# Who makes the low parts of the query, key, value and Fourier weights: VectorE in place of GpSimd

**Profiler page.** How to read it: one execution, slowest core, us unless ns; L and a number is a source line. 1 busy time by engine, 2 the same in 40 slices (tenths; PEclk the granted TensorE clock), 3 DMA queues, 4 the chain that set the end, 5 groups by cost and what they waited for, 6 DMA issues and landing times.

```text
span 1013.9 us, 13509 instructions
## 1 busy us (share of the span) xinstructions
PE 952.4 (94%) x5353; PEld 713.6 (70%) x5353; DVE 614.7 (61%) x821; ACT 422.1 (42%) x612; POOL 164.9 (16%) x101
## 2 busy tenths in 40 slices
PE   4999999989999999998999989998998999999996
PEld 4997777878999999987988746766776334333332
DVE  4568778786766777757558627786557232333333
ACT  4645953654544434336533425555323221212112
POOL 5001000000000000000758944454000000000000
PEclk9999999999999999999999999999997999999998
DMA  9745788544568777775645842223695799999992
GB/s 334 258 145 179 257 302 322 178 158 165 177 247 296 274 279 273 251 248 166 215 165 197 292 163 71 103 84 135 230 370 249 282 421 420 420 420 420 421 418 96
DMA packets 79873, 255.99 MB, mean 252 GB/s; under 512 B 4503, under 2 KB 8350, under 8 KB 66366
## 3 DMA queue, kind: packets, MB, share of 16 engines
q1 hardware_dynamic: 77200, 248.59, 66.0%
q0 software_dynamic: 1632, 5.04, 1.6%
q10 hardware_dynamic: 974, 1.45, 0.4%
HBM read 254.01 MB, written 1.05 MB: 252 GB/s over the span
## 4 chain that ended last, share of the span: by engine, by line
PE 77%; DVE 11%; DMA 4%; ACT 3%; issue 3%; POOL 2%; ACTq 0%; POOLq 0%; DVEq 0%
PE gemm_ps L1264 11%; PE gemm_ps L825 7%; PE gemm_ps L827 7%; PE gemm_ps L826 7%; PE gemm_ps L829 7%; PE gemm_ps L831 7%; PE gemm_ps L830 7%; PE gemm_ps L1310 6%; PE mix_ps L825 2%; PE mix_ps L826 2%; PE mix_ps L827 2%; DVE w_lo L486 2%; POOL w_lo L486 2%; DMA ring<-in_w_in_dram 2%; PE mix_ps L1320 1%
## 5 line engine op out<-in xcount | busy, mean ns | idle before, releaser
L480 ACT ACTIVATE w_hi<-ring 128x1024 fp32r<-128x1024 f32 (+2 forms) x222 | 227.1, 1034 | 244.5 <-PE gemm_ps L831 93.8
L486 DVE TENSOR_TENSOR w_lo<-ring,w_hi 128x1024 fp32r<-128x1024 f32 (+2 forms) x174 | 203.0, 1186 | 110.0 <-ACT w_hi L480 109.1
L829 PE MATMUL gemm_ps<-acts,w_hi 128*128 128x256 f32 x640 | 185.8, 290 | 7.7 <-DVE acts L1864 3.0
L825 PE MATMUL gemm_ps<-w_hi,acts 128*128 128x512 f32 (+2 forms) x448 | 175.4, 391 | 12.0 <-DVE w_lo L486 4.0
L830 PE MATMUL gemm_ps<-acts,w_hi 128*128 128x256 f32 x640 | 183.0, 286 | 0.0
L831 PE MATMUL gemm_ps<-acts,w_lo 128*128 128x256 f32 x640 | 183.0, 286 | 0.0
L827 PE MATMUL gemm_ps<-w_hi,acts 128*128 128x512 f32 (+2 forms) x448 | 170.2, 380 | 0.0
L826 PE MATMUL gemm_ps<-w_lo,acts 128*128 128x512 f32 (+2 forms) x448 | 169.9, 379 | 0.0
L486 POOL TENSOR_TENSOR w_lo<-ring,w_hi 128x1024 fp32r<-128x1024 f32 x48 | 128.9, 2704 | 82.8 <-ACT w_hi L480 82.7
L829 PEld LDWEIGHTS gemm_ps<-acts,w_hi 128*128 128x128 f32 x640 | 124.9, 195 | 10.1 <-issue 5.8
L830 PEld LDWEIGHTS gemm_ps<-acts,w_hi 128*128 128x128 f32 x640 | 125.0, 195 | 1.5 <-issue 1.2
(11 more groups left out here) (361 smaller groups left out, 1297.8 us busy)
## 6 DMA issues: line engine op xcount, KB each, us to landing
ring<-in_w_in_dram SPq DMA_DIRECT2D x56, 1024.0 KB, 6.1
ring<-in_w_mod_dram SPq DMA_DIRECT2D x32, 1024.0 KB, 5.4
ring<-in_w_ffn_in_dram SPq DMA_DIRECT2D x20, 1024.0 KB, 6.9
late_ring<-in_w_exp_down_dram SPq DMA_DIRECT2D x20, 1024.0 KB, 14.1
late_ring<-in_w_exp_gate_dram SPq DMA_DIRECT2D x18, 1024.0 KB, 14.0
late_ring<-in_w_exp_up_dram SPq DMA_DIRECT2D x18, 1024.0 KB, 11.9
ring<-in_w_ffn_out_dram SPq DMA_DIRECT2D x11, 1024.0 KB, 5.6
ring<-in_w_exp_up_dram SPq DMA_DIRECT2D x9, 1024.0 KB, 13.4
```

The costliest lines, as they stand in the source:

```text
L480: nc.scalar.activation(part(w_hi, u), raw_unit(u), ACT.Copy).then_inc(hi_made, 1)
L486: eng.tensor_tensor(part(w_lo, u), raw_unit(u), part(w_hi, u), ALU.subtract).then_inc(lo_made[unit["maker"]], 1)
L825: mm(dst, xh, wh, start=a_, stop=False, skip_group_check=True)
L829: mm(dst, wh, xh, start=a_, stop=False, skip_group_check=True)
```

**Starting point.**

- median of 3 runs: 1013.52 us (1013.13 to 1015.2)
- the profiled execution: 1015.71 us, span 1013.9 us
- busy: TensorE, VectorE, ScalarE, GpSimd: 952.4, 614.7, 422.1, 164.9 us
- low parts by VectorE, 174: 203.0 us, 1186 ns each
- low parts by GpSimd, 48: 128.9 us, 2704 ns each
- stretch 494 to 517 us: TensorE, VectorE, GpSimd busy: 23.00, 5.98, 21.88 us
- stretch 530 to 534 us: TensorE busy: 1.84 us
- stretch 534 to 540 us: granted clock of TensorE: 0.72

**Task.**

```python
def split_proj(p):
    b, n = p.shape[:2]
    q = p[..., Q_OFF:K_OFF].reshape(b, n, N_HEADS, 2, HEAD_DIM_2)
    k = p[..., K_OFF:V_OFF].reshape(b, n, N_HEADS, 2, HEAD_DIM_2)
    v = p[..., V_OFF:F_OFF].reshape(b, n, N_HEADS, 2 * HEAD_DIM_2)
    f = p[..., F_OFF:GA_OFF]
    ...
# in second_block:
    sh1, sc1, g1, sh2, sc2, g2 = [m[:, None, :] for m in jnp.split(jax.nn.silu(c) @ w_mod[l] + b_mod[l], 6, axis=-1)]
    ...
    h_l = modulate(rmsnorm(x_lat, norm1_g[l]), sh1, sc1)
    q_l, k_l, v_l, f_l, ga_l, gf_l = split_proj(h_l @ w_in[l])
    q_l = axial_rope(q_l, ang_row, ang_col)
    k_l = axial_rope(k_l, ang_row, ang_col)
    k_all = jnp.concatenate([k_c, k_l], axis=1)
    v_all = jnp.concatenate([v_c, v_l], axis=1)
    heads_l = blocked_latent_attention(q_l, k_all, v_all, lam)
```

**Change tried.** The 28 units of q, k, v and f get VectorE as their maker, and VectorE's program gets places for them: both q chunks ahead of the rotations, each with one set of modulation dots behind it, the k units and three v units between the rotations, and the rest after them. Two of the sets of dots that stood among the rotations move ahead of them. GpSimd keeps the other 20 units.

```diff
-        maker = None if not split else "dve" if name in ("in", "gate", "branch", "out1", "kc", "vc", "ffn_g", "ffn_u", "ffn_o", "ao_a", "ao_b", "out2_a", "out2_b") else "pool"
+        maker = None if not split else "dve" if name in ("in", "gate", "branch", "out1", "kc", "vc", "ffn_g", "ffn_u", "ffn_o", "ao_a", "ao_b", "out2_a", "out2_b", "q", "k", "v", "f") else "pool"
@@
             cols("x3", 0, TF, scale=lambda k: modT[:, 1, k, 0:1], shift=lambda k: modT[:, 0, k, 0:1])
 
 
+            lo_to("q", 0, -1)
+            mod_dots(1)
+            lo_to("q", 1, -1)
+            mod_dots(1)
+            ahead = [("k", 0, 0), ("k", 0, 0), ("k", 0, 3), ("k", 0, 3), ("k", 1, 2), ("k", 1, 3), ("v", 0, 2), ("v", 0, 2)]
             for j in range(8):
-                if j in (0, 2, 4, 6):
+                lo_to(*ahead[j])
+                if j in (4, 6):
                     mod_dots(1)
@@
             V_.nop().then_inc(sem("kv_ready"), 4)
-            mod_dots(3)
+            lo_to("v", 0, -1)
+            mod_dots(1)
+            lo_to("v", 1, -1)
+            mod_dots(1)
+            lo_to("f", 0, -1)
+            mod_dots(1)
```

**Predicted.** TensorE was taken to bound the query, key, value and Fourier products. Gains of 5.9 us less 3.3 of new waits make 2.6, plus perhaps 0.4 from less sharing: 1010.5 us expected, range 1007.5 to 1014.0.

**Outcome.** About level: a run takes 0.48% less time than it did.

| | before | after |
|---|---|---|
| median of 5 runs | 1013.58 us (1013.13 to 1015.2) | 1009.66 us (1007.15 to 1012.23) |
| ratio after to before | | 0.9952, 95% interval 0.9933 to 0.9972 |
| span of the profiled execution | 1013.9 us | 1007.6 us |
| low parts by VectorE | 174, 203.0 us | 202, 236.0 us |
| low parts by GpSimd | 48, 128.9 us | 20, 52.5 us |

What follows compares the result with a forecast made beforehand.

Steps and rivals of the forecast that it cites:

- The key piece comes some 12 us earlier: At the third key piece: moving its modulation piece ahead of the rotations brings it some 12 us earlier.
- a wait of 2.3 us and about 1.6 us of slow matmuls go: At the key products: TensorE's 2.3 us wait and 18 matmuls at 0.21 instead of 0.12 us go, about 3.9 us gained.
- Of the 2.4 us of waits at the value and Fourier products about 2 go: At the value and Fourier products: GpSimd's low parts hold TensorE back 2.4 us, of which about 2 is removed.
- the last value unit adds 0.5: At the last value unit: its low part stands behind rotation 7 on VectorE, a loss of about 0.5 us.
- The second key unit waits 2.3 us for VectorE: At the second key unit: its low part stands behind rotations 0 and 1, so TensorE waits about 2.3 us.
- The late start of the query products costs 0.5 us: At the first query unit: a late start of TensorE's products costs 0.5 us.
- VectorE no longer shares with GpSimd, perhaps 0.4 us: At the rotations: VectorE stops sharing its time with GpSimd, whose overlap stretches them, a gain of perhaps 0.4 us.
- The sum, 3.0 us, which reaches the end: Over the whole kernel: 5.9 less 3.3 is 2.6 us, plus perhaps 0.4, and the gain should reach the end.
- The way to the other side: At three places with new waits: TensorE's clock drops, costing 7 to 8 us, time 1015.7; slower had chance 0.14.

**Why the prediction came true, and which of its steps were off.**

The main cause. The changed kernel takes 1009.66 us against 1013.58, ratio 0.9952 (0.9933 to 0.9972), because weight pieces reach TensorE on time in the query, key, value and Fourier products: that stretch went from 98.9 to 95.5 us in the traces. It needs both parts of the change. Slots of the weight ring are freed by VectorE's dot products, so whatever makes VectorE late makes a piece late. Moving one set of dots ahead of the rotations frees the slot of a key piece sooner; taking the low parts from GpSimd keeps VectorE fast enough for the later ones. With the dots moved alone the ratio was 1.0014 and the stretch 103.7 us; with the maker changed alone 1.0007 and 101.6 us. Neither alone gains anything.

What GpSimd does to VectorE was measured by itself. Twenty-eight extra subtractions on GpSimd that no instruction waits for made the changed kernel slower by 3.9%: 1048.62 us is a ratio of 1.0338 to the kernel before, and the changed kernel stands at 0.9952 to the same. VectorE's low parts took 2304 instead of 1222 ns. How much of the gain is due to that and how much to the shorter low part itself (1.2 instead of 2.7 us) is open: no run leaves the low parts slow and VectorE undisturbed.

What each part of the forecast was worth can be read at instructions that both traces have, by the lead of the changed kernel at each:

| up to the start of | before, us | after, us | lead | forecast for the part | measured |
|---|---|---|---|---|---|
| the first scaled column | 488.10 | 486.80 | 1.30 | | |
| the first rotation's product, behind the queries | 516.76 | 515.90 | 0.86 | -0.5 | -0.44 |
| the fourth rotation's, behind the second key unit | 525.08 | 525.71 | -0.63 | -2.3 | -1.49 |
| the fifth rotation's, behind the late key piece | 538.56 | 535.20 | 3.36 | +3.9 | +3.99 |
| the last Fourier copy, behind the values | 586.96 | 582.32 | 4.64 | +1.5 | +1.28 |

- **The key piece comes some 12 us earlier, and a wait of 2.3 us and about 1.6 us of slow matmuls go.** Right. The transfer was issued at 510.11 instead of 524.77 us, the wait at that unit is gone, and the granted clock behind it is 1.00 instead of 0.72. The 1.6 had been counted as 18 matmuls at 0.21 us; 14 had that price, and the first one took 0.52. Together with them the unit took 4.6 us where 24 matmuls at 0.12 take 2.9.
- **Of the 2.4 us of waits at the value and Fourier products about 2 go, and the last value unit adds 0.5.** As waits this was too hopeful: it leaves 0.9, and 1.6 was measured. The fourth value unit stands behind the last rotation, and the first unit of the second value chunk behind that unit and one set of dots (made at 558.96 us, used at 560.24), and the prediction had priced the first of these two only. As time it was nearly right, 1.28 of 1.5, because a wait costs more than its length: the first matmul behind one takes 0.47 us here instead of 0.23, and four waits became two.
- **The second key unit waits 2.3 us for VectorE.** The place was right, the size was not: 1.3 us. VectorE's side was as forecast: its low part was ready 5.6 us after the rotated products, against 5.5. TensorE's side was misread. The chain shows the small rotation product as two instructions with 0.87 us together, and the prediction took that for two rotations of 0.4; there are 16 such instructions for 8 rotations, so each costs 0.87. TensorE had two of them to run there and not one of 0.4, arrived later and waited less. The place cost 1.49 us, as the first matmul behind the wait took 0.36 instead of 0.12. With that unit made ahead of the rotations the stretch was 1.5 us shorter, so the wait was on the path.
- **The late start of the query products costs 0.5 us.** Right: a wait of 0.2 and a slow first matmul cost 0.44.
- **VectorE no longer shares with GpSimd, perhaps 0.4 us.** This is the step that failed. It was entered as a small extra, and it is one of the two things that the gain needs. The dots fell from 33.9 to 19.5 us and two of the three rotation steps from 21.0 to 11.0. With the dots moved alone, without that relief, the next set ended about 8.3 us behind its undisturbed price, the first value piece came late, and nothing was gained.
- **The sum, 3.0 us, which reaches the end.** 3.3 was measured in the stretch and 3.9 between the medians, and the lead of 4.6 us at the end of the stretch is still 4.6 at 700 us. The second key unit cost 0.8 less than forecast, and that covers the 0.4 of the sharing, which has no row of its own, and what the values gave less. That the sum held with the sharing step missed is luck in part: both parts were forecast together. For the dots alone the same terms gave about 1010.5, and 1016.45 was measured, with the kernel before at 1015.16 beside it.
- **The way to the other side: each new wait also drops TensorE's clock, and the time is 1015.7.** It didn't happen. (Three places at 7 to 8 us against a gain of 5.9 would give 1014.6 to 1015.6, not 1015.7.) The granted clock stayed at 1.00, that is 2.4 GHz, through the new waits of 1.3 and 1.1 us. It did fall to the lower level, 1.2 GHz, behind the wait of 2.3 us in the kernel before, behind a wait of 3.3 us with the dots put back, and behind waits of 3.4 and 4.3 us with the dots moved alone.

Why one engine's work stretches another's: the Trainium skill, "SBUF — State Buffer", section "Who interferes with whom", says that a VectorE instruction with two inputs in SBUF contends with a GpSimd instruction that reads SBUF. Its section "Summary: rules for kernel authors" says that of such two the one that is issued second is blocked fully until the first has finished. The traces agree. In the kernel before, a step of a rotation started while GpSimd made a low part:

```profile
524.15 2.83 POOL L486 TENSOR_TENSOR w_lo<-ring,w_hi 128x1024 fp32r<-128x1024 f32 x1 [6.48 <-ACT w_hi L480]
525.38 2.15 DVE L2180 TENSOR_TENSOR arena<-arena,tables_sb 128x512 f32<-128x512 f32 x1
```

The low part ended at 526.98 us and the step at 527.53, 0.55 later, which is near the 0.69 that the step takes undisturbed. The rotation step that reads one input from PSUM takes 0.69 us in every kernel, GpSimd busy or not, while the two steps with both inputs in SBUF range from 0.69 to 2.9 us, dots from 1.28 to 3.5 and low parts from 1.2 to 3.4. GpSimd loses too: its subtraction takes 2.4 us when VectorE leaves it alone and 3.06 on average against a busy VectorE.

**What to carry to other kernels.**

Before work is left with GpSimd because that engine is idle, look at what VectorE runs at the same time: if both read two operands from SBUF, compare the mean duration of one VectorE instruction with GpSimd busy and without. Where slots are freed in order, one late consumer moves the wait to the next piece, so follow every later piece of the ring before you book the first wait that goes as a gain. Price a wait with the slow matmul behind it, 0.24 us here. And when a chain row says "x2", find out whether that is one piece of work or two.

**What the runs showed that was not expected.**

The extra 28 subtractions on GpSimd, 85.7 us of work off every dependency, cost 35.9 us in the stretch. Moving a set of dots ahead of two rotations, with all else the same, lengthened the stretch by 4.8 us, because the early key piece let GpSimd work just beside VectorE's rotations and dots. Both come from the same contention between VectorE and GpSimd, which in the kernel before had cost VectorE 24 us of this stretch and showed as longer instructions of VectorE, not as a wait.
